# Scores of two attention steps issued together in a fused encoder layer

### What does this kernel compute?

```python
z = h @ w_in                                   # q, k, v of attention; q, k, v, gate of retention; merge gates
qa, ka = rope(rmsnorm(qa)), rope(rmsnorm(ka))  # 4 heads, 2 maps of 64 each
sc = einsum('bhmqd,bhmkd->bhmqk', qa, ka) * 64 ** -0.5
p = softmax(sc);  w = p[:, :, 0] - lam * p[:, :, 1]
oa = rmsnorm(w @ va) * (1 - lam_init)          # S = 2048, no mask
y = retention(qr, kr, vr) + flipped retention  # chunks of 128, decayed state from chunk to chunk
y = rmsnorm(y) * silu(ret_gate)
merged = sigmoid(ma + b0) * (oa @ w_branch_a) + sigmoid(mr + b1) * (y @ w_branch_r)
return merged @ w_out
```

### Which lines change?

Steps are taken in pairs: TensorE waits for both exponentials of a pair, issues the scores of the next two steps, then the other work of both, then the values of both. The probabilities get a fourth place, so the exponential of step J waits for the values of step J - 4 instead of J - 3. The projection tiles are split (6 + 2 of their 8 matmuls, or 4 + 4) over the even steps; transposes of the attention output and of the projected tiles share a bank and a copy; the weights `qk1` get a place of their own, are loaded earlier, and `rqk` takes the place of `qk0`. The work of the other engines is placed at other steps to match. The arithmetic is the same.

```diff
-    PT = [view(146 * K + i * 2 * K, BF16, [2, 2, 256]) for i in range(3)]
+    WSD = view(56 * K, BF16, [NCH, 512])
+    PT = [view(a, BF16, [2, 2, 256]) for a in (146 * K, 148 * K, 150 * K, 128 * K + 256)]
...
     def act_exp(act, J):
         b = J % 2
         act.wait_ge(SMM.sem, SMM.at(J))
-        if J >= 3:
-            act.wait_ge(PVM.sem, PVM.at(J - 3))
-        act.activation(out=PT[J % 3], in_=pp[b][:, :].rearrange("p (m t c) -> p m t c", m=2, t=2), func=AF.Exp,
+        if J >= 4:
+            act.wait_ge(PVM.sem, PVM.at(J - 4))
+        act.activation(out=PT[J % 4], in_=pp[b][:, :].rearrange("p (m t c) -> p m t c", m=2, t=2), func=AF.Exp,
...
+    def pe_turn_both(pe, rope_done, qr, key, P, turned):
+
+        pe.wait_ge(rope_done[0].sem, rope_done[0].at(rope_done[1]))
+        if P >= 0:
+            pe.wait_ge(EPD.sem, EPD.at((P, 'out')))
+        pe_transposes(pe, 7, key, [qr[:, j * 128:(j + 1) * 128] for j in range(4)] + [
+            ONE_[:, qt, :] for qt in range(2) if P >= 0]).then_inc(QTT.sem, QTT.up(turned))
...
+    PAIRED = 256
+
     def pe_fill(pe, J):
...
         if P < 16:
-            if kp == 0:
-                pe_tile(pe, 'rv', P, 6, 512)
+            if kp == 0 and P:
+                pe_tile(pe, 'qk1', P, 7, 512, range(0, 6))
+            if kp == 2:
+                pe_tile(pe, 'qk1', P, 7, 512, range(6, 8) if P else range(8))
+                pe_tile(pe, 'v1', P, 6, 256)
             if kp == 4:
-                pe_tile(pe, 'qk1', P, 6, 512)
-            if kp == 5 and P:
-                pe_epi_transpose(pe, P - 1)
+                pe_tile(pe, 'rv', P, 6, 512, range(0, 6))
             if kp == 6:
-                pe_tile(pe, 'v1', P, 7, 256)
+                pe_tile(pe, 'rv', P, 6, 512, range(6, 8))
+                pe_turn_both(pe, (QDN, NT + P), QR[P % 2], ('qkt', 1, P), P - 1, ('qk', 1, P))
         elif P < 24:
             if kp == 0:
-                pe_tile(pe, 'rqk', rqk_pair(p)[0], 6, 512)
-            if kp == 1 and P > 16:
-                pe_kv(pe, p - 1, kv_bank(p - 1))
+                pe_tile(pe, 'rqk', rqk_pair(p)[0], 6, 512, range(0, 6))
             if kp == 2:
-                pe_tile(pe, 'rqk', rqk_pair(p)[1], 6, 512)
-            if kp == 3:
-                pe_rqk_transpose(pe, p, 0)
-            if kp == 5:
-                pe_epi_transpose(pe, P - 1)
-                pe_rqk_transpose(pe, p, 1)
+                pe_tile(pe, 'rqk', rqk_pair(p)[0], 6, 512, range(6, 8))
+                if p:
+                    pe_rqk_transpose(pe, p - 1, 1)
+            if kp == 4:
+                if p:
+                    pe_kv(pe, p - 1, 7)
+                pe_tile(pe, 'rqk', rqk_pair(p)[1], 6, 512, range(0, 4))
+            if kp == 6:
+                pe_tile(pe, 'rqk', rqk_pair(p)[1], 6, 512, range(4, 8))
+                pe_turn_both(pe, (QPR, ('r', p, 0)), QR[0], ('rt', p, 0), P - 1, ('r', p, 0))
         elif P < 32:
             if kp == 0 and p > 8:
                 pe_out_transposes(pe, P - 2)
-            if kp == 2:
-                pe_kv(pe, p - 1, kv_bank(p - 1))
+            if kp == 1 and p == 8:
+                pe_rqk_transpose(pe, 7, 1)
+            if kp == 3 if p == 8 else kp == 2:
+                pe_kv(pe, p - 1, 6)
...
     def act_fill(act, J):
...
-        if kp == 0 and 1 <= P <= 16:
-            act_qk_rs(act, 1, P - 1)
         if kp == 0 and P >= 25:
             act_y_square(act, p - 1)
         if P < 16:
+            if kp == 4:
+                act_qk_square(act, 1, P)
             if kp == 6:
-                act_qk_square(act, 1, P)
+                act_qk_rs(act, 1, P)
...
     def pe_mixer(pe):
...
-        for J in range(256):
+        for J in range(0, PAIRED, 2):
+            pe.wait_ge(EXP.sem, EXP.at(J + 1))
+            if J + 2 < 256:
+                pe_scores(pe, J + 2)
+                pe_scores(pe, J + 3)
+            pe_fill(pe, J)
+            pe_fill(pe, J + 1)
+            pe_pv(pe, J)
+            pe_pv(pe, J + 1)
+        for J in range(PAIRED, 256):
             pe.wait_ge(EXP.sem, EXP.at(J))
...
     def pool_mixer(pool):
         pool_tables_end(pool)
+        pool_win(pool, 'qk1')
         pool_win(pool, 'rv')
         for n in range(NT):
             if n == NT - 1:
                 pool_win(pool, 'v1')
-                pool_win(pool, 'qk1')
+                pool_win(pool, 'rqk')
```

More of the change, by code:

```diff
@@ L209, in write_program @@
     WSA = view(194 * K, BF16, [NCH, 512]); WSB = view(132 * K, BF16, [NCH, 512]); WSC = view(202 * K, BF16, [NCH, 256])
-    PT = [view(146 * K + i * 2 * K, BF16, [2, 2, 256]) for i in range(3)]
-    o = 128 * K + 256
-    AC0 = view(o, F32, [2, 130]); ONE_ = view(o + 2080, BF16, [2, 128])
+    WSD = view(56 * K, BF16, [NCH, 512])
+    PT = [view(a, BF16, [2, 2, 256]) for a in (146 * K, 148 * K, 150 * K, 128 * K + 256)]
+    AC0 = view(206 * K, F32, [2, 130]); ONE_ = view(206 * K + 1040, BF16, [2, 128])
     DM = view(176 * K + 256, F32, [2, 2, 128]); XI = view(178 * K + 256, F32, [2, 2, 128])
@@ L240, in write_program @@
     W2L = [sig('w2_loaded%d' % i) for i in range(2)]
-    WAI = {k: sig('win_loaded_' + k) for k in ('a', 'b', 'c')}
+    WAI = {k: sig('win_loaded_' + k) for k in ('a', 'b', 'c', 'd')}
     MWL = [sig('mw_loaded%d' % i) for i in range(4)]
@@ L813, in act_decay @@
         act.activation(out=DM, in_=DM, func=AF.Exp).then_inc(DCA.sem, DCA.up('dm'))
-    WSLOT = {'rg': ('a', WSA), 'qk0': ('b', WSB), 'v0': ('c', WSC), 'rv': ('a', WSA), 'qk1': ('b', WSB),
-             'v1': ('c', WSC), 'rqk': ('a', WSA)}
+    WSLOT = {'rg': ('a', WSA), 'qk0': ('b', WSB), 'v0': ('c', WSC), 'rv': ('a', WSA), 'qk1': ('d', WSD),
+             'v1': ('c', WSC), 'rqk': ('b', WSB)}
     WSRC = {'rg': (wr_d, 0), 'rv': (wr_d, 1), 'rqk': (wr_d, 2), 'qk0': (wqk_d, 0), 'qk1': (wqk_d, 1),
@@ L822, in pool_win @@
         slot, w = WSLOT[load]
-        before = {'rv': 'rg', 'qk1': 'qk0', 'v1': 'v0', 'rqk': 'rv'}.get(load)
+        before = {'rv': 'rg', 'rqk': 'qk0', 'v1': 'v0'}.get(load)
         if before:
             pool.wait_ge(TZ.sem, TZ.at((before, NT - 1)))
+        if load == 'qk1':
+            pool.wait_ge(NMU.sem, NMU.at(('m', 3, NCH - 1)))
+            pool.wait_ge(SPL[3].sem, SPL[3].at('out'))
         src = block_of(*WSRC[load], NCH)
@@ L836, in pool_win_first, with pe_tile @@
         pool_win(pool, 'v0')
-    def pe_tile(pe, load, n, b, cols):
+    def pe_tile(pe, load, n, b, cols, ks=range(NCH)):
         slot, w = WSLOT[load]
-        if n == FIRST_TILE.get(load, 0):
-            pe.wait_ge(WAI[slot].sem, WAI[slot].at(load))
         key = (load, n)
-        before = BANK[b].take(key)
-        if before:
-            pe.wait_ge(BANK[b].sem, before)
+        if 0 in ks:
+            if n == FIRST_TILE.get(load, 0):
+                pe.wait_ge(WAI[slot].sem, WAI[slot].at(load))
+            before = BANK[b].take(key)
+            if before:
+                pe.wait_ge(BANK[b].sem, before)
         g, t = n // 4, n % 4
-        for k in range(NCH):
+        for k in ks:
             if load == 'rg' and t == 0:
@@ L851, in pe_tile @@
                            start=(k == 0), stop=(k == NCH - 1))
-        mm.then_inc(TZ.sem, TZ.up(key))
+        if NCH - 1 in ks:
+            mm.then_inc(TZ.sem, TZ.up(key))
     FIRST_TILE = {}
@@ L875, in qk_bank @@
     def qk_bank(pr, n):
-        return (n % 2, 2 + n % 2 if n < NT - 2 else 7) if pr == 0 else (6, 7)
+        return (n % 2, 2 + n % 2 if n < NT - 2 else n - 8) if pr == 0 else (7, 7)
     def act_qk_square(act, pr, n):
@@ L957, in qk_copy @@
         eng.wait_ge(QTT.sem, QTT.at(('qk', pr, n)))
-        copy_to(eng, QKT[pr][:, :, n * 128:(n + 1) * 128],
-                ps_bf(b, 512).rearrange("p (a t) -> p a t", a=4)).then_inc(BANK[b].sem, 1)
+        copied = copy_to(eng, QKT[pr][:, :, n * 128:(n + 1) * 128],
+                         ps_bf(b, 512).rearrange("p (a t) -> p a t", a=4))
+        if pr == 0 or n == 0:
+            copied.then_inc(BANK[b].sem, 1)
     def v_bank(pr, n):
-        return 4 + n % 2 if pr == 0 else 7
+        return 4 + n % 2 if pr == 0 else 6
     def v_copy(eng, pr, n):
@@ L1012, in dve_rqk_copy @@
         dve.wait_ge(QTT.sem, QTT.at(('r', p, s)))
-        dve.tensor_copy(out=RT[:, :, n * 128:(n + 1) * 128],
-                        in_=ps_bf(7, 512).rearrange("p (a t) -> p a t", a=4)).then_inc(BANK[7].sem, 1)
+        copied = dve.tensor_copy(out=RT[:, :, n * 128:(n + 1) * 128],
+                                 in_=ps_bf(7, 512).rearrange("p (a t) -> p a t", a=4))
+        if s:
+            copied.then_inc(BANK[7].sem, 1)
     def two_places(dtype, off0, off1, n):
@@ L1079, in pe_pv @@
             if pr:
-                pe.wait_ge(BANK[7].sem, BANK[7].at(('v1', NT - 1)))
+                pe.wait_ge(BANK[6].sem, BANK[6].at(('v1', NT - 1)))
         if kp == 0 and J:
@@ L1087, in pe_pv @@
                     mm = pe.matmul(ps(4 + qt, m * 130, m * 130 + 129),
```

(101 more changed lines are left out.)

### Where does the old version spend its time?

How to read it: one execution, slowest core, us unless ns; L and a number is a source line. 1 busy time by engine, 2 the same in 40 slices (tenths; PEclk the granted TensorE clock), 3 DMA queues, 4 the chain that set the end, 5 groups by cost and what they waited for, 6 DMA issues and landing times.

```text
span 1735.3 us, 28770 instructions; the slowest of 8 cores (1724.8 to 1735.3 us)
## 1 busy us (share of the span) xinstructions
PE 1612.9 (93%) x10072; PEld 804.8 (46%) x10072; DVE 766.1 (44%) x1460; ACT 640.4 (37%) x975; POOL 266.3 (15%) x350
## 2 busy tenths in 40 slices
PE   0399999999999998999999889999999999999999
PEld 0244444444444354556555554444444444444444
DVE  2544434344356484655565785445522222212111
ACT  1332211222124666777766783215412221211100
POOL 0000101000103151101235452102100101000100
PEclk9999999999999999999999999999999999999999
DMA  9946667876928012000100125636354454644633
GB/s 243 254 112 147 144 166 158 185 152 146 186 62 158 29 26 38 2 2 2 26 2 7 34 39 117 127 49 146 69 102 74 76 89 100 138 76 83 102 70 95
DMA packets 60971, 166.21 MB, mean 96 GB/s; under 512 B 6560, under 2 KB 10784, under 8 KB 60832
## 3 DMA queue, kind: packets, MB, share of 16 engines
q0 software_dynamic: 34416, 92.32, 32.3%
q1 hardware_dynamic: 24240, 67.85, 12.0%
q10 hardware_dynamic: 2176, 4.19, 1.0%
HBM read 239.87 MB, written 16.78 MB: 148 GB/s over the span
## 4 chain that ended last, share of the span: by engine, by line
PE 85%; DMA 5%; DVE 3%; issue 3%; ACT 2%; POOL 1%; ACTq 1%; DVEq 0%; POOLq 0%; SPq 0%
PE pp L563 17%; PE pp L535 17%; PE pp L539 17%; PE pp L850 9%; PE pp L1087 6%; PE pp L1557 6%; PE pp L1058 4%; PE pp L1602 3%; DMA arena<-xT 2%; PE pp L1571 1%; PE pp L1580 1%; DMA arena<-w_ada 1%; PE pp L335 1%; PE pp L939 1%; ACT arena L1068 1%
## 5 line engine op out<-in xcount | busy, mean ns | idle before, releaser
L535 PE MATMUL pp<-arena 128*128 128x512 bf16 x1408 | 337.7, 382 | 10.3 <-ACT arena L476 4.8
L539 PE MATMUL pp<-arena 128*128 128x512 bf16 x1408 | 335.0, 381 | 0.0
L563 PE MATMUL pp<-arena 128*128 128x512 bf16 x1408 | 305.2, 379 | 1.3 <-DVE arena L646 1.3
L634 DVE TENSOR_TENSOR arena<-arena,pp 128x512 bf16<-128x512 f32 x176 | 121.0, 688 | 403.8 <-PE pp L539 391.1
L590 ACT ACTIVATE arena<-pp 128x512 f32<-128x512 f32 x176 | 105.1, 598 | 474.9 <-PE pp L535 474.9
L1068 ACT ACTIVATE arena<-pp 128x1024 bf16<-128x1024 f32 x256 | 250.7, 1023 | 69.2 <-PE pp L1058 67.6
L535 PEld LDWEIGHTS pp<-arena 128*128 128x128 bf16 x1408 | 138.0, 98 | 180.0 <-issue 18.1
L539 PEld LDWEIGHTS pp<-arena 128*128 128x128 bf16 x1408 | 138.4, 98 | 168.2 <-issue 3.9
L563 PEld LDWEIGHTS pp<-arena 128*128 128x128 bf16 x1408 | 137.7, 98 | 169.1 <-issue 4.6
L850 PE MATMUL pp<-arena 128*128 128x512 bf16 (+1 forms) x896 | 183.8, 355 | 3.3 <-DMA arena<-w_qk 2.8
L1087 PE MATMUL pp<-arena 128*128 128x129 bf16 x2048 | 159.9, 221 | 9.3 <-DVE arena L1108 9.3
(11 more groups left out here) (142 smaller groups left out, 1279.7 us busy)
## 6 DMA issues: line engine op xcount, KB each, us to landing
arena<-w_ada SPq DMA_DIRECT2D x72, 512.0 KB, 8.8
arena<-f1w POOLq DMA_DIRECT2D x44, 512.0 KB, 10.1
arena<-f2w POOLq DMA_DIRECT2D x44, 512.0 KB, 7.1
x_kept<-arena SPq DMA_DIRECT2D x32, 256.0 KB, 6.5
arena<-x_kept SPq DMA_DIRECT2D x16, 512.0 KB, 5.2
outT<-arena SPq DMA_DIRECT2D x16, 512.0 KB, 4.9
arena<-f1w POOLq DMA_DIRECT2D x16, 384.0 KB, 13.1
arena<-f2w POOLq DMA_DIRECT2D x16, 384.0 KB, 11.3
```

The lines of the kernel that those rows point to most:

```text
L535: mm = pe.matmul(ps(2 * q), lhsT=W1s[n][j % 3][:, k, fl * 128:(fl + 1) * 128], rhs=HTG[n][half][:, k, :], start=(k == 0), stop=(k == NCH - 1))
L539: mm = pe.matmul(ps(2 * q + 1), lhsT=W3s[n][j % 3][:, k, fl * 128:(fl + 1) * 128], rhs=HTG[n][half][:, k, :], start=(k == 0), stop=(k == N ...
L563: mm = pe.matmul(ps(4 + half), lhsT=W2s[n][j % 2][:, f, dl * 128:(dl + 1) * 128], rhs=GT[n][:, f, half * 512:(half + 1) * 512], start=(f = ...
L634: dve.tensor_tensor(out=GT[n][:, f, half * 512:(half + 1) * 512], in0=SL[n][q], in1=ps(2 * q + 1), op=ALU.mult).then_inc(GLU.sem, GLU.up(( ...
```

### How long did it take before?

| | |
|---|---|
| time, median of 3 | 1735.72 us |
| the profiled execution's own time | 1736.88 us |
| its span, slowest core (all: 1724.8 to 1735.3) | 1735.3 us |
| busy share TensorE / VectorE / ScalarE / GpSimd | 93% / 44% / 37% / 15% |
| score matmuls (L1058), x1024 | 100.8 us busy, 275 ns each, first at 654.7, last at 1042.5 us |
| value matmuls (L1087), x2048 | 159.9 us busy, 221 ns each |
| projection tiles (L850) between 640 and 1070 us, x584 | 122.7 us busy |
| exponentials (L1068), x256 | 250.7 us busy, 1023 ns each |

### Faster or slower?

Change in run time: +1.9%.

The changed kernel takes 1768.25 us (median; 1735.52 for the kernel before in the same runs): a ratio of 1.0189, 95% interval 1.0179 to 1.0200, so 32.7 us slower. 1752 was forecast, with a range of 1734 to 1768. A few executions run slower, at a lower granted clock of whole dies (two of the ten here, 1902 and 2041 us, and the profiled one of the fourth experiment), and the ratios and intervals leave them out.

The account below looks back on a forecast made before the run. The prediction took the alternation of ScalarE's exponentials and TensorE in the attention stream as the bound, with a pause per pair. Its terms, 5 - 4 - 5 + 21 = 17 us slower, gave 1752 us, range 1734 to 1768.

Parts of the forecast that it names:

- A pair has a pause of 0.87 us: Attention stream: ScalarE idles 0.87 us per pair awaiting the next scores, so a pair costs at least 2.8 us.
- The first half costs 5 us more: First half of the stream: square and small activations inside pairs, eight steps 12.4 us against 12.1, 16 blocks 5 more.
- the start returns 4: Start of the stream: the earlier weight load returns about 4 us.
- The third quarter gains 5 us: Third quarter of the stream: eight steps take 11.3 us against 12.0, about 5 us less.
- In the last quarter the copy and the square fall between two exponentials: Last quarter: TensorE waits behind ScalarE's copy wait and square; eight steps 14.5 us against 11.5, 21 us over seven.
- The strongest way to the other side: TensorE's turnover sets the pace; joining score groups saves 23 us over 128 pairs, time 1713; chance of faster 0.13.

Follow-up runs that it names:

- the fourth experiment: In the third quarter of the changed kernel, GpSimd's second turn held until VectorE has read the attention accumulators: 1784.09 us, ratio 1.0278 to the kernel before.

### Why the prediction fell short: the waits were seen, the clock and a held operation were not

The main cause of the measured 32.7 us is that, in the last seven query blocks, the second exponential of a pair stands behind a copy and a square on ScalarE, and TensorE waits for both exponentials before it goes on. With the pairing undone in the last quarter alone the kernel took 1739.8 us, a ratio of 1.0010 (0.9985 to 1.0036) to the kernel before. With only the square moved behind the second exponential it took 1749.33 us. These blocks cost 29.2 of the 30.7 us by which the stream grew in the profile. These waits were forecast. Two other steps of the forecast failed: it put TensorE's clock at nothing, where the clock cost 7.3 us on the slowest core, and it gave the third quarter a gain of 5 us, where 1.0 us was lost.

Point by point:

- *A pair has a pause of 0.87 us, as the next scores wait for its second exponential.* Held. With the pairing ScalarE idles 0.80 to 0.88 us ahead of an undisturbed pair, and 1.94 us of exponentials follow: 2.75 us, near the 2.8 forecast.
- *The first half costs 5 us more, the start returns 4.* The first was about half as large, +2.8 us (2.7 to 3.1 on the eight cores). The second is not shown: no row stood behind the 4; on the profiled core a wait of 2.8 us for these weights is gone and the start is 2.4 us earlier, but on the eight cores the start moved by -8.7 to +4.8 us.
- *The third quarter gains 5 us (11.3 us per block against 12.0).* Wrong: it lost 1.0 us, and seven of its eight blocks took 12.1 to 12.5 us. The step took the pause as the only limit. The change also moved a GpSimd operation (1.27 us) to the start of the epilogue, and there an operation of VectorE on two columns, both inputs in SBUF, took 1.04 us instead of 0.22; TensorE waited 4.7 us in seven blocks for accumulators that are read behind it. With GpSimd held back until the epilogue was over the operation took 0.22 us, the blocks 11.66, and the kernel 1765.39 us. With GpSimd held back only until the accumulators were read, the squares behind them were held instead, and the kernel's ratio rose from 1.0189 to 1.0278. The Trainium skill, in "SBUF — State Buffer", under "SBUF: two separate sides", says that VectorE and GpSimd share a pair of ports under an exclusive lock, and that a VectorE operation with two SBUF inputs blocks while a GpSimd operation that reads SBUF holds it; by that rule these operations must be placed apart. The three traces agree: in the changed kernel GpSimd's 1.27 us began at 881.72, and the VectorE operation, begun at 881.95, ended with them after 1.05 us.
- *In the last quarter the copy and the square fall between two exponentials; 3 us per block, 21 in all.* Held for the waits: with idle TensorE kept busy by unused matmuls, so that only the waits were left, the seven blocks cost 21.9 us more than before, at 14.4 us for a block.
- *Nothing was forecast of TensorE's clock.* This is the term that was missing. In the changed kernel TensorE sat idle for 2.84 us in such a block, the granted clock then fell (0.59 in a window of 3 us, 0.50 in others, which is the lower level of 1.2 GHz), and eight score matmuls took 1.04 instead of 0.61 us. The unused matmuls in the idle stretch alone brought the clock of these blocks from 0.86 to 1.00, the blocks from 108.00 to 100.74 us (7.3 us, on the slowest cores) and the time to 1761.93 us. The Trainium skill, in "TensorE: Matmul & The Clock Gate", under "HAM oscillation — how this bites in real kernels", tells of a loop whose waits throttle TensorE anew in each round; the trace agrees in six of the seven blocks, where the clock fell and its mean was 0.75 to 0.89.
- *The strongest way to the other side: fewer changes between score and value matmuls make the kernel 23 us faster.* The saving is there: eight score matmuls issued together took 0.61 us, where four alone took 0.39, and the busy time of scores and values fell from 260.7 to 228.0 us. But it did not set the pace. Even with the last quarter unpaired, so that three quarters are paired without that stall, the time was that of the kernel before.

The forecast sum was 17 us (5 - 4 - 5 + 21). Of the 14 us by which the stream exceeded it 7.3 are the clock and 6.0 the third quarter; in the rest the two smaller terms nearly cancel (2.2 us less in the first half, 1.6 more at the start), and the waits of the last quarter are 0.9 more.

What stays open: 8.5 us of the last seven blocks remained with the square moved. The trace puts them in TensorE's waits for exponentials (16.7 us, against 4.3 before). The pause at each pair and two small activations between two exponentials (0.29 and 0.21 us) are candidates, and they were not taken apart.

### What carries over to other kernels?

When a consumer is made to wait for a group of results instead of one, everything that the producer does inside the group becomes a wait of the consumer: look for in-order work between the members, and move it behind the last one, where a gap is anyway. Price a new idle stretch of TensorE twice, once for its length and once for what the matmuls behind it take if the granted clock falls. And when GpSimd work is moved, look at what VectorE does with two SBUF inputs at its new place, and who waits for that.

### What did the runs show of the hardware?

The granted clock fell in six of the last seven blocks of the slowest core, each a stretch of light work: in five of them during or right behind an idle of TensorE of 2.76 to 3.27 us, in one some 2 us ahead of its idle (1.93 us). The seventh kept the clock at 1.00 throughout although it had an idle of 2.76 us; it took 14.37 us, the others 14.8 to 16.6. So the same idle did not bring it down each time. Eight matmuls of 128x512 (1.89 us) in that idle kept the clock at 1.00, and so were worth 7.3 us over seven blocks of the slowest core although nothing used their results. A VectorE operation on 128x2 elements took 0.22 us alone and 1.04 us (mean of seven) beside a GpSimd operation of 1.27 us, with both inputs in SBUF.
